# Two-layer hybrid block: merge operands begun one unit earlier, more input rooms, the last group norm spread over seven units

**Profiler page.** The page is one execution under the profiler, slowest core; times in us unless marked ns, Lnnn a source line. Parts: engine busy times, 40 slices in busy tenths (PEclk is TensorE's granted clock), DMA queues, the critical chain, the costliest instruction groups (busy, mean ns, idle before and its releaser), DMA issues.

```text
span 2926.7 us, 48287 instructions
## 1 busy us (share of the span) xinstructions
PE 2745.0 (94%) x20205; PEld 1521.5 (52%) x20438; DVE 1480.3 (51%) x2420; ACT 1161.1 (40%) x2091; POOL 1070.6 (37%) x934
## 2 busy tenths in 40 slices
PE   7999999999999989989899999899999999998997
PEld 3564555564446534436455445544444767673443
DVE  8963423316985342140677556762267455555212
ACT  4214324436874443242787322222144222325221
POOL 2313221120120148332777325776223112313661
PEclk9999999999999999999999999999999999999999
DMA  3733111120221364203000211232022112116322
GB/s 138 139 100 109 44 47 37 41 82 8 81 91 40 111 227 134 97 30 109 23 19 32 81 48 51 78 97 75 30 76 87 42 35 89 35 42 248 115 94 87
DMA packets 122458, 230.56 MB, mean 79 GB/s; under 512 B 15936, under 2 KB 37056, under 8 KB 122240
## 3 DMA queue, kind: packets, MB, share of 16 engines
q1 hardware_dynamic: 99200, 189.18, 20.3%
q10 hardware_dynamic: 23040, 38.28, 3.7%
HBM read 162.79 MB, written 63.44 MB: 77 GB/s over the span
## 4 chain that ended last, share of the span: by engine, by line
PE 55%; POOL 6%; DVE 4%; ACT 3%; issue 2%; DMA 1%; SPq 0%; POOLq 0%; DVEq 0%; ACTq 0%
PE bank L601 37%; PE bank L604 1%; PE bank L3042 1%; PE bank L3035 1%; POOL arena L2448 1%; POOL arena L632 1%; PE bank L1986 1%; PE bank L1968 1%; PE bank L2317 1%; PE bank L2569 1%; PE bank L3025 1%; POOL arena L2446 1%; PE bank L2327 1%; PE bank L561 1%; PE bank L2340 1%
## 5 line engine op out<-in xcount | busy, mean ns | idle before, releaser
L601 PE MATMUL bank<-arena 128*128 128x512 bf16 (+1 forms) x7800 | 1762.7, 382 | 59.7 <-DVE arena L853 17.2
L601 PEld LDWEIGHTS bank<-arena 128*128 128x128 bf16 (+2 forms) x8016 | 779.1, 98 | 1014.7 <-issue 70.6
L632 POOL TENSOR_TENSOR arena<-arena 128x512 bf16<-128x512 f32 (+2 forms) x364 | 493.1, 1376 | 1180.1 <-ACT arena L623 1179.6
L658 ACT ACTIVATE arena<-bank 128x512 f32<-128x512 f32 x144 | 85.2, 592 | 427.2 <-PE bank L601 410.4
L623 ACT ACTIVATE arena<-arena 128x512 bf16<-128x512 f32 (+2 forms) x364 | 204.6, 613 | 11.0 <-DMA arena<-in_dense 7.0
L604 PE MATMUL bank<-arena 128*128 128x256 bf16 (+1 forms) x1152 | 121.8, 269 | 0.0
L604 PEld LDWEIGHTS bank<-arena 128*128 128x128 bf16 x1152 | 110.4, 98 | 11.3
L853 DVE SCALAR_TENSOR_TENSOR arena<-arena,bank 128x512 f32<-128x512 f32 x80 | 54.3, 685 | 121.9 <-PE bank L601 91.9
L859 DVE TENSOR_TENSOR arena<-bank,arena 128x512 f32<-128x512 f32 x32 | 22.1, 691 | 158.5 <-PE bank L601 139.2
L883 POOL TENSOR_TENSOR arena<-arena 128x512 f32<-128x512 f32 x64 | 81.0, 1267 | 56.6 <-DVE arena L851 40.7
L1481 DVE TENSOR_TENSOR arena<-arena 128x16 f32<-128x16 f32 (+9 forms) x182 | 96.7, 531 | 6.4
(11 more groups left out here) (401 smaller groups left out, 3833.5 us busy)
## 6 DMA issues: line engine op xcount, KB each, us to landing
arena<-in_dense SPq DMA_DIRECT2D x356, 256.0 KB, 3.0
gates_first<-arena ACTq DMA_DIRECT2D x72, 256.0 KB, 2.1
arena<-gates_first SPq DMA_DIRECT2D x36, 512.0 KB, 5.1
gates_second<-arena ACTq DMA_DIRECT2D x72, 256.0 KB, 2.1
arena<-gates_second SPq DMA_DIRECT2D x36, 512.0 KB, 4.7
arena<-in_xT SPq DMA_DIRECT2D x16, 512.0 KB, 4.8
y_first<-arena SPq DMA_DIRECT2D x2, 2048.0 KB, 7.1
arena<-y_first SPq DMA_DIRECT2D x8, 512.0 KB, 7.6
```

The lines of the kernel that those rows point to most:

```text
L601: op = e.matmul(out, w[:, a, own, u.m0:u.m0 + u.mw], k.operand(u.src, b, kk, u.n), start=kk + n == 0, stop=kk == u.kt - 1 and n == 2)
L632: e.tensor_tensor(w[:, 1, ks, :], k.staged(t, half), w[:, 0, ks, :], ALU.subtract).then_inc(*k.up("weight_low", i, half))
L658: e.activation(k.gate_out[:, slot, :], ps, ACT.Copy).then_inc(*done)
```

**Old kernel.**

| | before |
|---|---|
| median of 3 runs | 2928.03 us (2926.9 to 2930.65) |
| the profiled execution, its own time | 2927.94 us |
| its span in the trace | 2926.7 us |
| busy TensorE (PE) | 2745.0 us, 94% |
| busy TensorE weight load (PEld) | 1521.5 us, 52% |
| busy VectorE (DVE) | 1480.3 us, 51% |
| busy ScalarE (ACT) | 1161.1 us, 40% |
| busy GpSimd (POOL) | 1070.6 us, 37% |
| mean granted TensorE clock | 0.981 of full speed |

**Task.**

```python
def hybrid_layer(x, norm_g, w_in, ...):                    # layer one
    proj = rmsnorm(x, norm_g) @ w_in
    y_a = s5_mixer(...) * jax.nn.silu(z_a)                 # branch 0, 512 channels
    y_b = mlstm_mixer(...) * jax.nn.silu(z_b)              # branch 1, 512 channels
    y_c = dsa_mixer(...) * jax.nn.silu(z_c)                # branch 2, 512 channels
    ys = jnp.stack([y_a, y_b, y_c], axis=2)
    branch = jnp.einsum('blnw,nwd->blnd', ys, w_branch)
    gates = jax.nn.sigmoid(gate_pre.reshape(bsz, seq, N_BRANCH, D_MODEL))
    merged = jnp.sum(gates * branch, axis=2)
    return x + merged @ w_out

def hybrid_layer_2(x, norm_g, w_in, ...):                  # layer two
    ...
    y_sb = stick_breaking_attention(...) * jax.nn.silu(sb_gate)   # branch 0, 512 channels
    y_ssd = rms_norm(ssd_mixer(...) * jax.nn.silu(z), ssd_norm_g) # branch 1, 1024 channels
    y_rw, rw_gate = rwkv7_mixer(...)                              # branch 2, 512 channels
    y_rw = y_rw * jax.nn.silu(rw_gate)
    merged = g_sb * (y_sb @ w_out_sb) + g_ssd * (y_ssd @ w_out_ssd) + g_rw * (y_rw @ w_out_rw)
    return x + merged @ w_o

def rwkv7_mixer(...):
    ...                                                    # y from a scan, 8 heads of 64
    mean = jnp.mean(y, axis=-1, keepdims=True)             # group norm of each head
    var = jnp.mean(jnp.square(y - mean), axis=-1, keepdims=True)
    y = ((y - mean) * lax.rsqrt(var + GN_EPS)).reshape(b, s, RW_WIDTH) * ln_g + ln_b
    y = y + bonus.reshape(b, s, RW_WIDTH)
    return y.astype(slab.dtype), gate
```

**Patch.** In each merge, the silu and the gating of a tile (or the rounding of an ungated tile) are issued one step ahead of the step that makes it ready. In layer one, the third and fourth input tiles of branch 0 get rooms in memory that branch 1's operand takes later, all four of branch 0 are loaded in the first step, and the first two branch gates are loaded between the second and the third of them. In layer two, the last block's group norm is spread over steps 1 to 6, with its own two rooms (tiles of the mixer that are no longer used), and ScalarE loads the function table of the merge in the first step, that of the norm's roots at the fifth step (counted from 0), and that of the merge again behind it. The weights that load into wide slots late in the merge wait for the end of the mixer's state instead of the end of the group norm.

```diff
                 if before is not None:
                     e.wait_ge(*k.at("weight_low", *before))
                 if t.after_narrow:
-                    e.wait_ge(*k.at("rwkv_over"))
+                    mixer_over(k, e, 2)
                     e.wait_ge(*early_ready(k, 7))
                 n = t.kt * t.ncol // 2
...
     k.top = b + 4 * T
-    k.src["branch12"], k.src["branch11"] = k.take_pair(4, T), k.take_pair(4, T)
+    k.src["branch12"] = k.take_pair(4, T)
+    behind = k.arena[:, k.top:k.top + 4 * T].rearrange("p (n t) -> p n t", n=4)
+    k.src["branch11"] = k.take_pair(4, T)
     total = k.take(12, BANK)
     k.src["branch10"] = k.take_pair(4, T)
     s.gate, s.gated, rooms = k.take(3, T), k.take(2, BANK), k.take(4, T)
     of_h = [k.h_floats[:, T * n:T * (n + 1)] for n in range(8)]
-    s.y_in = {(0, kk): rooms[:, kk % 2, :] for kk in range(4)}
+    s.y_in = {(0, kk): (rooms, behind)[kk // 2][:, kk % 2, :] for kk in range(4)}
     s.y_in.update({(1, kk): of_h[kk] for kk in range(4)})
-    s.z_in = {(0, kk): rooms[:, 2 + kk % 2, :] for kk in range(4)}
+    s.z_in = {(0, kk): (rooms, behind)[kk // 2][:, 2 + kk % 2, :] for kk in range(4)}
...
 
+def norm_rooms(s, blk):
+
+    if blk < NB - 1:
+        return s.sq, s.mean
+    return [v.rearrange("p c i d -> p (c i d)").rearrange("p (i t) -> p i t", i=4) for v in (s.Gt, s.H)]
+
+
...
+
     units = [("branch", (layer, g, 0, t, half)) for g in range(4) for t in range(2) for half in range(HALVES)]
     last = [([], [], ("out", (layer, KD - 1, 0, 1)))]
     if layer == 1:
         units = [("gate", (1, P * n, 0, half)) for n in (22, 23) for half in range(HALVES)] + units
-        loads = [[(0, 0), (0, 1)], [(0, 2)], [(0, 3)], [(2, 0), (2, 1)], [(2, 2), (2, 3), (1, 0), (1, 1)], [(1, 2), (1, 3)]]
+        loads = [[(0, kk) for kk in range(4)], [(2, 0), (2, 1)], [(2, 2), (2, 3)], [], [(1, 0), (1, 1)], [(1, 2), (1, 3)]]
         made = [[x] for x in [(0, kk) for kk in range(4)] + [(2, kk) for kk in range(4)] + [(1, kk) for kk in range(4)]]
     else:
-        loads = [[(1, 0), (1, 1), (2, 0), (2, 1), (2, 2), (2, 3), (1, 2), (1, 3)], [], [], [], [(1, 4)], [(1, 5)], [(1, 6)], [],
+        loads = [[(1, 0), (1, 1), (1, 2), (1, 3), (2, 0), (2, 1), (2, 2), (2, 3)], [], [], [(1, 4)], [(1, 5)], [], [(1, 6)],
                  [(1, 7)]]
-        made = [["norm"], [(1, 0), "mean"], [(1, 1), "square"], ["affine", (1, 2)], [(1, 3)], [(2, 0)], [(2, 1)], [(2, 2)],
-                [(2, 3)], [(1, 4)], [(1, 5)], [(1, 6)], [(1, 7)]]
+        made = [[], ["mean"], [(1, 0), "centred"], [(1, 1), "square"], [(1, 2)], [(1, 3), "roots"], ["affine"], [(2, 0)], [(2, 1)],
+                [(2, 2)], [(2, 3)], [(1, 4)], [(1, 5)], [(1, 6)], [(1, 7)]]
     more = lambda v: v + [[]] * (len(units) - len(v))
...
+def merge_begun(layer):
+
+    steps = merge_steps(layer)
+    begun = [merge_tiles(made) for loads, made, key in steps[1:]] + [[]]
+    return begun, merge_tiles(steps[0][1])
+
+
 def room_free(k, layer, i, kk):
 
-    if layer == 1 and i == 0 and kk >= 2:
-        return merge_ready(k, 1, 0, kk - 2)
     if layer == 1 and i == 2:
-        return merge_ready(k, 1, 0, 2 + kk // 2)
+        return merge_ready(k, 1, 0, kk // 2)
     if layer == 2 and i == 1 and kk >= 4:
...
-    s = k.merge[layer]
     mixer_over(k, e, layer)
     if layer == 2:
         e.wait_ge(*early_ready(k, 7))
+    begun, at_once = merge_begun(layer)
     for n, (loads, made, key) in enumerate(merge_steps(layer)):
-        if "norm" in made:
+        if "centred" in made:
             act_group_norm(k, e, NB - 1, 0)
+        if "roots" in made:
+            e.preload_act_table_set(ROOTS)
             act_group_norm(k, e, NB - 1, 1)
+            e.preload_act_table_set(GATES)
         if n == 0:
             e.preload_act_table_set(GATES)
+            for i, kk in at_once:
+                act_merge_begin(k, e, layer, i, kk)
         for i, kk in merge_tiles(made):
-            gated = MERGE_Z[layer][i] is not None
-            if gated:
-                z = s.z_in[i, kk]
-                e.wait_ge(*k.at(f"merge_z{i}{kk}", layer))
-                e.activation(z, z, ACT.Silu).then_inc(*k.up("merge_scalar", "silu", layer, i, kk))
+            if MERGE_Z[layer][i] is not None:
                 e.wait_ge(*k.at("merge_vector", "gated", layer, i, kk))
-            else:
-                e.wait_ge(*k.at(f"merge_y{kk % 4}", layer, i, kk))
-                e.wait_ge(*k.at("fused", "half_gains"))
-            scale = 1.0 if gated else k.vec("ssd_norm_g_2", kk)
-            e.activation(k.src[f"branch{layer}{i}"][:, 0, kk, :], merge_input(k, layer, i, kk), ACT.Copy, scale=scale).then_inc(
-                *k.up("merge_scalar", "high", layer, i, kk))
+                if (layer, i, kk) == (1, 1, 0):
+                    e.wait_ge(*merge_ready(k, 1, 0, 2))
+                    e.wait_ge(*merge_ready(k, 1, 0, 3))
+                act_merge_high(k, e, layer, i, kk, 1.0)
+        for i, kk in begun[n]:
+            act_merge_begin(k, e, layer, i, kk)
         yield key
 
 
+def act_merge_begin(k, e, layer, i, kk):
+    if MERGE_Z[layer][i] is not None:
+        z = k.merge[layer].z_in[i, kk]
+        e.wait_ge(*k.at(f"merge_z{i}{kk}", layer))
+        e.activation(z, z, ACT.Silu).then_inc(*k.up("merge_scalar", "silu", layer, i, kk))
+    else:
+        e.wait_ge(*k.at(f"merge_y{kk % 4}", layer, i, kk))
+        e.wait_ge(*k.at("fused", "half_gains"))
+        act_merge_high(k, e, layer, i, kk, k.vec("ssd_norm_g_2", kk))
+
+
+def act_merge_high(k, e, layer, i, kk, scale):
+    e.activation(k.src[f"branch{layer}{i}"][:, 0, kk, :], merge_input(k, layer, i, kk), ACT.Copy, scale=scale).then_inc(
+        *k.up("merge_scalar", "high", layer, i, kk))
+
+
 def dve_merge(k, e, layer):
 
-    s = k.merge[layer]
     if layer == 1:
         mixer_over(k, e, layer)
-    for loads, made, key in merge_steps(layer):
-        if "norm" in made:
+    begun, at_once = merge_begun(layer)
+    for n, (loads, made, key) in enumerate(merge_steps(layer)):
+        if "centred" in made:
             dve_group_norm(k, e, NB - 1, 0)
         if "affine" in made:
             dve_group_norm(k, e, NB - 1, 2)
+        for i, kk in at_once if n == 0 else ():
+            dve_merge_gated(k, e, layer, i, kk)
         for i, kk in merge_tiles(made):
+            if low_by_pool(layer, i, kk):
+                continue
             y, pair = merge_input(k, layer, i, kk), k.src[f"branch{layer}{i}"]
+            e.wait_ge(*k.at("merge_scalar", "high", layer, i, kk))
             if MERGE_Z[layer][i] is not None:
-                if i < 2:
-                    e.wait_ge(*k.at(f"merge_y{kk % 4}", layer, i, kk))
-                elif layer == 2:
-                    e.wait_ge(*k.at("rwkv_over"))
-                e.wait_ge(*k.at("merge_scalar", "silu", layer, i, kk))
-                e.scalar_tensor_tensor(out=y, in0=y, scalar=0.5, in1=s.z_in[i, kk], op0=ALU.mult, op1=ALU.mult).then_inc(
-                    *k.up("merge_vector", "gated", layer, i, kk))
-                if not low_by_pool(layer, i, kk):
-                    e.wait_ge(*k.at("merge_scalar", "high", layer, i, kk))
-                    e.tensor_tensor(pair[:, 1, kk, :], y, pair[:, 0, kk, :], ALU.subtract).then_inc(
-                        *k.up("merge_vector", "low", layer, i, kk))
+                e.tensor_tensor(pair[:, 1, kk, :], y, pair[:, 0, kk, :], ALU.subtract).then_inc(
+                    *k.up("merge_vector", "low", layer, i, kk))
             else:
-                e.wait_ge(*k.at("merge_scalar", "high", layer, i, kk))
                 e.scalar_tensor_tensor(out=pair[:, 1, kk, :], in0=y, scalar=k.vec("ssd_norm_g_2", kk), in1=pair[:, 0, kk, :],
                                        op0=ALU.mult, op1=ALU.subtract).then_inc(*k.up("merge_vector", "low", layer, i, kk))
+        for i, kk in begun[n]:
+            dve_merge_gated(k, e, layer, i, kk)
         yield key
+
+
+def dve_merge_gated(k, e, layer, i, kk):
+    s = k.merge[layer]
+    if MERGE_Z[layer][i] is None:
+        return
+    y = merge_input(k, layer, i, kk)
+    if i < 2:
+        e.wait_ge(*k.at(f"merge_y{kk % 4}", layer, i, kk))
+    elif layer == 2:
+        e.wait_ge(*k.at("rwkv_over"))
+    e.wait_ge(*k.at("merge_scalar", "silu", layer, i, kk))
+    e.scalar_tensor_tensor(out=y, in0=y, scalar=0.5, in1=s.z_in[i, kk], op0=ALU.mult, op1=ALU.mult).then_inc(
+        *k.up("merge_vector", "gated", layer, i, kk))
 
...
 
 def sp_merge(k, e, layer):
     s = k.merge[layer]
-    gates = k.io["gates_first" if layer == 1 else "gates_second"]
     if layer == 1:
         e.wait_ge(*k.at("d_vector", "chosen", NB - 1))
     else:
         sp_gates_begin(k, e, layer)
     for n, (loads, made, key) in enumerate(merge_steps(layer)):
         for i, kk in loads:
-            free = room_free(k, layer, i, kk)
-            if free is not None:
-                e.wait_ge(*free)
-            if (i, kk) in s.y_in:
-                y, stored = MERGE_Y[layer][i]
```

(49 more changed lines are left out.)

**Outcome.** Faster: a run takes 0.55% less time than it did.

| | before | after |
|---|---|---|
| median of 4 runs | 2928.86 us (2926.9 to 2930.65) | 2912.57 us (2909.54 to 2915.73) |
| the profiled execution, its own time | 2927.94 us | 2912.67 us |
| its span in the trace | 2926.7 us | 2911.4 us |
| busy TensorE | 2745.0 us, 94% | 2760.6 us, 95% |
| busy ScalarE | 1161.1 us, 40% | 1163.5 us, 40% |

The ratio is 0.9945 (95% interval 0.9927 to 0.9962): 16.3 us faster, where 24 were forecast. The busy times of TensorE can't be compared, since the trace before lacks some matmul records (7800 of the costliest group against 8016).

A forecast was written before the change was run, and what follows sets the result against it. The prediction took TensorE to bound both merges: 12.4 + 10.4 = 22.8 us of waits plus 5.2 us of half clock make 28.0 us, of which 24 should go, giving 2904 us, between 2897 and 2912.

The forecast's parts named there:

- The sum of what can go: Both merges: 22.8 us of TensorE's waits plus 5.2 us of half clock behind them, 28.0 us, of which 24 should go.
- The terms of the forecast for layer one: Layer one's merge: waits of 2.1 and 3.6 us for low parts, 6.7 us for VectorE's reads, plus half clock behind them.
- this term of the sum: Layer two's merge: 10.4 us of TensorE's waits for VectorE's reads can go, with half clock behind them.
- all but one short wait: Both merges: 24 of 28.0 us go; one short wait stays, as in layer two's first units, since loads share a busy DMA.
- The step that failed: Layer two's merge: earlier silu and gating and the spread norm free ScalarE's gate tanh, so TensorE's 10.4 us of waits can go.
- The way to the other side: Bunched loads and two table loads delay layer two's first tanh: waits grow 5.2 us, layer one gains nothing, 2933 us; slower 0.02.

**Why the prediction had the direction and layer one, and missed layer two.**

The kernel took 2912.57 us instead of 2928.86, 16.3 us less; the forecast was 24 less, 2904 us, and a range that ended at 2912. The gain came from layer one's merge, 14.5 us, most of it from the new rooms and early loads; layer two's merge gave 1.5 us, since its weights landed hardly earlier than before.

**The sum of what can go: about right.** The forecast put 22.8 us of TensorE's waits in the two merges and 5.2 us of half clock behind them. When layer one's change was there and 3.5 MB were taken from ahead of layer two's weights (1.5 MB issued later; 2 MB, the z of branch 2, not loaded at all, so that this kernel leaves out part of the program), the two merges together were 25.2 us shorter than before (14.4 and 10.8), and the whole took 2903.25 us.

**Layer one: the main cause of the gain; its size came out, in part by luck.** Its matched stretch fell from 136.8 to 122.3 us, 14.5 of the 16.3 us; with layer one's change alone the kernel took 2912.89 us, as fast as with both. The terms of the forecast for layer one, 12.4 us of waits and 2.2 us of half clock, add up to 14.6. That this is so near is partly luck: 2.8 us of waits stayed, and a stretch at half clock that the sum left out went too, 12 matmuls behind a wait of 2.2 us that took 4.45 us where 12 took 2.76 us at full clock. The forecast also put all of layer one's waits down to ScalarE's waits for the gating. The larger share came from the rooms: with new rooms and early loads, but silu and gating in the same unit as before, the stretch took 126.2 us, so 10.7 us come from loading branch 0's third and fourth operand at once (no wait for their low parts, no half clock behind it) and 3.9 from beginning a unit ahead. In that run ScalarE still waited 20.1 us for VectorE, which cost TensorE 6.3 us of waits: most of those waits cost nothing.

**Layer two: here the prediction failed; this term of the sum was mis-sized.** The forecast let all but one short wait go, in both layers together 24 of 28.0 us. Layer two had three waits, 10.4 us in all, and about 3 us of half clock behind them. These waits did go, but one new wait of 9.8 us and 2.2 us of half clock behind it came in their place, so that layer two's stretch is only 1.5 us shorter. The step that failed is the one that counted on ScalarE's order of work and put a busy DMA down to one short wait. What holds layer two after the change is when its weights land. From 2624 to 2650 us the DMA engines are busy all the time; the loads issued together land one behind the other, 1.27 us for 512 KB, and the weights for the next units are among the last. ScalarE splits weights in program order, waits 10.6 us for them, and behind it stand the gate's tanh, which VectorE's read of a PSUM bank waits for, and the norm's Ln, which reads a PSUM bank itself. Before the change ScalarE already waited 7.0 us at these splits, with a tanh behind it, and the change brought the landing of the weights forward by only 1.1 us against the end of the mixer. With 1.5 MB taken from ahead of the weights they landed 4.0 us earlier than in the changed kernel, TensorE's wait fell from 9.8 to 5.8 us and layer two's stretch by 3.6 us; with 2 MB more taken away they landed 9.0 us earlier, the wait fell to 0.7 us and the stretch by 9.3 us, with all of ScalarE's work in place.

The Trainium skill (DMA: Bandwidth & Descriptors, Where 436 GB/s comes from) puts the ceiling of the ports at 435 GB/s; the trace agrees, with 387 GB/s over these 26 us and 512 KB per 1.27 us, 413 GB/s, in the middle of them. By that ceiling little is to be had from faster transfers here; they can be fewer or better ordered. The same section of the Trainium skill has a core's share of HBM, about 358 GB/s, as what binds transfers between HBM and SBUF; the trace does not agree, as these loads on one core moved 387 GB/s.

**The way to the other side: the right place, the wrong size.** As the strongest way to a loss the forecast named bunched loads and the two added table loads in layer two, with waits there that grow by half. The bunched loads were what kept layer two from gaining; the table loads were not: they were all there in the run with 3.5 MB less ahead of the weights, which waited 0.7 us for the Ln. In the changed kernel one of them, 1.28 us, stands between the tanh and the Ln and so is part of the 9.8 us. The waits did not grow in sum, and layer one gained in full.

**What was tried and did not help** tells the cause from its rivals. With the Ln one step earlier, ahead of the splits that wait for the weights, its wait went and 10.1 us of others came (the kernel took 2914.09 us): the tanh was still behind the splits. With two weight splits four units later the wait for the Ln fell to 0.8 us, and 7.0 us came up at a later gate (the kernel took 2913.8 us): weights that were split later kept the rooms of later weights, the issuing queue waited for them, and the gate's load stood behind it in the queue. Moving the place on ScalarE moves the wait; moving the bytes removes it.

What stays open: parts of the program that the change does not touch differ between the two traces, -4.4 us before layer one's merge and +3.5 us between the merges. The traces of the changed kernel and of all six experiments had the first, 3.1 to 4.4 us. A part of it lies in one wait of TensorE in the first 60 us, 11.1 us in the one trace before and 8.3 to 9.8 us in the seven others; no run was made to find its cause.

**What to carry to other kernels.**

Before counting on a wait that hangs on an engine's order of work, look at the DMA share of that stretch and at what the engine itself waits for there. Here the share was 0.99 to 1.03 and the engine waited for loads, and the time at which the last-issued bytes landed was the next limit; it can be worked out from the rows as bytes ahead in the queue by the measured rate. Loads that fill new rooms early belong behind those that are wanted sooner; and a stage of an in-order engine that waits for a transfer (a weight split) should not stand ahead of small work that frees PSUM banks, but the order of the queue has to be looked at together with it. When the same wait comes back under another name after a reordering, as it did here twice, look for what both orders wait for.

**What the runs showed of the hardware.**

- Transfers of one issuing queue landed in the order of issue while it was full: eight of 512 KB, issued from 2623.4 to 2627.2 us, landed at 2629.3 to 2638.8 us, some 1.3 us apart, and a 256 KB weight transfer then took 11 us from issue to landing, where the median of all 356 loads of weights in the program before is 3.0 (the page's list of DMA issues).
- A wait of TensorE of 9.8 us was followed by 4.45 us at a granted clock of 0.50. The waits of 1.2 and 1.6 us in layer one after the change were followed by none: from 1011 to 1049 us the granted clock was 1.00, and so it was from 2658 to 2800 us. In the kernel before, a wait of 2.2 us in layer one was followed by 4.6 us at 0.63 on the mean, and one of 3.2 us in layer two by 5.5 us at 1.00 (2677 to 2682.5 us).
- A switch of ScalarE's table took 1.28 us, and the next activation began 0.01 us later (2652.20 behind a load that began at 2650.91 and took 1.28). The Trainium skill (ScalarE: Activation LUTs, What ACT_TABLE_LOAD costs) has 1283 ns for the load, with which the trace agrees, and 1380 ns of drain with it, which this trace does not show between the two: the load began 0.02 us behind the end of the activation before it.
